# Hybrid layers that start their projections on the unnormed input, group sums between output tiles, and copied attention outputs

**Profiler page.** The page is one execution under the profiler, slowest core; times in us unless marked ns, Lnnn a source line. Parts: engine busy times, 40 slices in busy tenths (PEclk is TensorE's granted clock), DMA queues, the critical chain, the costliest instruction groups (busy, mean ns, idle before and its releaser), DMA issues.

```text
span 1138.2 us, 21392 instructions
## 1 busy us (share of the span) xinstructions
PE 1052.4 (92%) x8373; PEld 991.5 (87%) x8373; DVE 849.0 (75%) x1745; ACT 680.3 (60%) x1329; POOL 71.8 (6%) x92
## 2 busy tenths in 40 slices
PE   4999989699999999988899999998999998999996
PEld 3999867598999999877798999998988887898885
DVE  5998767668998897765658998887656666746664
ACT  5667664557555556665557655555647664647662
POOL 0000112212000001110103000000000001000001
PEclk9999989999999999998899999999999999999998
DMA  7454323236877764433235887765334324434300
GB/s 312 146 203 168 121 75 111 75 112 241 293 291 267 259 223 149 151 110 111 75 112 208 343 316 271 265 214 182 113 112 149 109 78 153 149 111 149 106 8 37
DMA packets 51091, 190.02 MB, mean 167 GB/s; under 512 B 3888, under 2 KB 28720, under 8 KB 30128
## 3 DMA queue, kind: packets, MB, share of 16 engines
q1 hardware_dynamic: 50992, 188.66, 46.4%
HBM read 187.59 MB, written 1.05 MB: 166 GB/s over the span
## 4 chain that ended last, share of the span: by engine, by line
PE 70%; issue 14%; DVE 10%; ACT 4%; POOL 2%; DMA 0%; POOLq 0%; ACTq 0%; DVEq 0%
PE bank L640 68%; DVE w_lo L1639 3%; PE bank L1042 1%; ACT w_hi L1148 1%; DVE arena L1896 1%; POOL arena L2292 1%; POOL arena L2283 1%; DVE arena L2251 1%; DVE h_lo L1671 1%; DVE sq L1645 1%; DVE h_lo L1653 1%; ACT arena L1414 0%; DVE xT L2255 0%; DMA xT<-x 0%; DVE arena L1872 0%
## 5 line engine op out<-in xcount | busy, mean ns | idle before, releaser
L640 PE MATMUL bank<-h_hi,w_hi 128*128 128x256 f32 x1544 | 445.2, 288 | 9.7 <-ACT h_hi L1166 8.3
L640 PE MATMUL bank<-h_hi,w_lo 128*128 128x256 f32 x1544 | 439.2, 284 | 9.5 <-DVE w_lo L1639 9.5
L640 PE MATMUL bank<-h_lo,w_hi 128*128 128x256 f32 x1544 | 439.9, 285 | 1.1 <-DVE h_lo L1671 0.9
L1639 DVE TENSOR_TENSOR w_lo<-raw_sb,w_hi 128x1024 fp32r<-128x1024 f32 (+1 forms) x297 | 360.0, 1222 | 91.5 <-ACT w_hi L1148 90.9
L1148 ACT ACTIVATE w_hi<-raw_sb 128x1024 fp32r<-128x1024 f32 (+1 forms) x297 | 309.6, 1051 | 74.5 <-PE bank L640 74.4
L640 PEld LDWEIGHTS bank<-h_hi,w_hi 128*128 128x128 f32 x1544 | 296.4, 192 | 25.0 <-issue 19.6
L640 PEld LDWEIGHTS bank<-h_hi,w_lo 128*128 128x128 f32 x1544 | 296.2, 192 | 10.2 <-DVE w_lo L1639 10.2
L640 PEld LDWEIGHTS bank<-h_lo,w_hi 128*128 128x128 f32 x1544 | 296.0, 192 | 2.0 <-DVE h_lo L1671 1.3
L640 PE MATMUL bank<-g_hi,w_hi 128*128 128x256 f32 x672 | 193.6, 288 | 16.6 <-DVE g_lo L1692 7.6
L640 PE MATMUL bank<-g_hi,w_lo 128*128 128x256 f32 x672 | 191.4, 285 | 0.0
L640 PE MATMUL bank<-g_lo,w_hi 128*128 128x256 f32 x672 | 191.4, 285 | 0.0
(11 more groups left out here) (193 smaller groups left out, 1171.9 us busy)
## 6 DMA issues: line engine op xcount, KB each, us to landing
raw_sb<-w_up SPq DMA_DIRECT2D x44, 1024.0 KB, 4.8
arena<-w_ada SPq DMA_DIRECT2D x24, 1024.0 KB, 6.5
raw_sb<-w_down SPq DMA_DIRECT2D x22, 1024.0 KB, 4.9
raw_sb<-w_ssd_in SPq DMA_DIRECT2D x20, 1024.0 KB, 4.8
raw_sb<-w_qz SPq DMA_DIRECT2D x20, 1024.0 KB, 4.8
raw_sb<-w_ssd_out SPq DMA_DIRECT2D x8, 1024.0 KB, 4.8
raw_sb<-w_attn_in SPq DMA_DIRECT2D x8, 1024.0 KB, 4.8
raw_sb<-w_out SPq DMA_DIRECT2D x32, 256.0 KB, 3.6
```

The costliest lines, as they stand in the source:

```text
L640: return pe.matmul(out, lhsT, rhs, start=start, stop=stop, skip_group_check=True)
L1639: dve.tensor_tensor(lo_of(v), raw_of(v), hi_of(v).bitcast(F32), ALU.subtract).then_inc(sem("wlo"), 1)
```

**Old kernel.**

| | before |
|---|---|
| median of 3 runs | 1139.09 us (1137.38 to 1141.79) |
| the profiled execution | 1139.51 us |
| its span | 1138.2 us |
| mean granted TensorE clock | 0.977 of full speed |
| TensorE busy | 1052.4 us (92%) |
| VectorE busy | 849.0 us (75%) |
| ScalarE busy | 680.3 us (60%) |
| GpSimd busy | 71.8 us (6%) |
| chain that ended last | TensorE 70%, issue 14%, VectorE 10%, ScalarE 4%, GpSimd 2% |

**Reference program.**

```python
def rmsnorm(x, g):
    y = x * lax.rsqrt(jnp.mean(x * x, axis=-1, keepdims=True) + EPS)
    return y * g
...
# SSD mixer: norm over each of four groups of y * silu(z), then the output product
yg = rmsnorm((y * jax.nn.silu(z)).reshape(b, s, G, -1), 1.0).reshape(b, s, -1) * norm_g
return yg @ out_w
...
# attention: per head, after softmax and values
o = rmsnorm(o, subln_g) * (1.0 - lambda_init)
return o.reshape(b, s, -1) @ out_w
...
# hybrid mixer, twice: the projections are u = h @ w_in, with h = rmsnorm(x, g_pre) * (1 + scale) + shift,
# where scale, shift and the gate of the output come from silu(c) @ w_ada + b_ada
(qm, km, vm, zm, qn, kc, vc, ks, vs, kw, vw, gl, zn) = jnp.split(u, offs, axis=-1)
```

**Modification.** There are three parts, and at the very start VectorE splits the first weights ahead of the first norm.

- Hybrid layers: the first seven projected tiles (four of k and v, three of q) use `x * g` without 1/rms. The shift is carried along as two extra columns of the operand (a high and a low part), so a tile has 258 columns. VectorE multiplies each result by 1/rms out of PSUM and ScalarE adds the shift's product. While they run, VectorE norms all eight input tiles and both engines split them again for the remaining tiles. GpSimd now adds the squares, and three q tiles that stood between the later compression steps now stand ahead of them.
- SSD mixer: the sum of squares of a group is placed between the two tiles of its step, or ahead of both, and the output operands are split one head earlier.
- Attention: ScalarE copies each head's values out of PSUM, the next head's values wait for the square and not for the normed output, and VectorE does one projected item earlier than the head's output.

```diff
...
+HS = S + 2
...
-GROUP_SUM_AT = {11: 0, 18: 1, 27: 2}
+GROUP_SUM_AT = {11: (0, 1), 17: (1, 1), 27: (2, 0)}
+
+
+def core_steps():
+
+
+    steps = {at: [(what, 2 * n), (what, 2 * n + 1)] for at, what, n in CORE_FILL}
+    for at, (g, behind) in GROUP_SUM_AT.items():
+        steps[at].insert(behind, ("sum", g))
+    return steps
+
+
+CORE_STEPS = core_steps()
...
         plan += [(f"w_kv{n}", i, 2, KD * P) for i in range(2)]
+        plan += [(f"w_qz{n}", i, 2, KD * P) for i in (0, 1)]
         plan += [(f"w_vsg{n}", 0, 2, KD // 2 * VSG)]
-        plan += [(f"w_qz{n}", i, 2, KD * P) for i in (0, 1, 8, 9)]
+        plan += [(f"w_qz{n}", i, 2, KD * P) for i in (8, 9)]
...
-BURST = "VVVVVV--"
 STEADY = "GGGGGGG-"
-NORM_ADDS = ("GVGVGVV-", STEADY, STEADY, STEADY, BURST, "--------")
-
-LATE = (N_FFN0, N_MIX1, N_FFN1)
+NORM_ADDS = ("GVGVGVV-", STEADY, STEADY, STEADY, STEADY, "GGGGGG--")
+
+LATE = (N_FFN0, N_MIX1, N_FFN1, N_HYB0, N_HYB1)
 
 
 OPERAND_SETS = [(N_MIX0, True), (N_FFN0, False), (N_FFN0, True), (N_MIX1, False), (N_FFN1, False), (N_FFN1, True),
-                (N_HYB0, True), (N_HYB1, True)]
+                (N_HYB0, False), (N_HYB0, True), (N_HYB1, False), (N_HYB1, True)]
...
+                        mm(out[:, 0:width], wh, operand(k, 0, width), k == 0, False)
                         if made is not None:
                             pe.wait_ge(sem("hlo"), operands(*made, k))
-                        mm(out, wh, tile(h_lo, k), False, False)
+                        mm(out[:, 0:S], wh, tile(h_lo, k), False, False)
                         if k == 0:
                             pe.wait_ge(sem("wlo"), u + 1)
-                        last = mm(out, wl, tile(h_hi, k), False, k == KD - 1)
+                        last = mm(out[:, 0:width], wl, operand(k, 0, width), False, k == KD - 1)
                         if k == KD - 1:
                             last.then_inc(sem("unit"), 1)
                         elif freed:
-                            last.then_inc(sem("hfree"), 1)
+                            last.then_inc(sem(freed), 1)
...
-                    for at, what, n in CORE_FILL:
-                        if at != h:
-                            continue
-                        for k in (2 * n, 2 * n + 1):
-                            if what == "z":
-                                m = CONV_TILES + k
-                                project([UNIT_OF["w_ssd_in", m]], [ring(("in", m))[:, 0:S]])
-                            else:
-                                if k == 0:
-                                    accumulators("ssd")
-                                out_step(UNIT_OF["w_ssd_out", k], k, k % GU_SLOTS, k == 0)
-                    if h in GROUP_SUM_AT:
-                        group_sum(GROUP_SUM_AT[h])
+                    for what, k in CORE_STEPS.get(h, ()):
+                        if what == "z":
+                            m = CONV_TILES + k
+                            project([UNIT_OF["w_ssd_in", m]], [ring(("in", m))[:, 0:S]])
+                        elif what == "out":
+                            if k == 0:
+                                accumulators("ssd")
+                            out_step(UNIT_OF["w_ssd_out", k], k, k % GU_SLOTS, k == 0)
+                        else:
+                            group_sum(k)
...
                     if h:
-                        pe.wait_ge(sem("ao"), h)
+                        pe.wait_ge(sem("aosq"), h)
...
             def hybrid_projections(layer):
-                norm_sum(N_HYB0 + layer)
-                u0 = UNIT_OF[f"w_kv{layer}", 0]
-                project([u0, u0 + 1, u0 + 2], [ring(("kv", layer, m))[:, 0:S] for m in range(3)], (N_HYB0 + layer, True))
-                project([u0 + 3], [ring(("kv", layer, 3))[:, 0:S]])
+                def first(tiles, made=None, freed=None):
+                    project([UNIT_OF[f"w_{what}{layer}", m] for what, m in tiles],
+                            [ring((what, layer, m))[:, 0:HS] for what, m in tiles], made, freed, HS)
+
+                n = N_HYB0 + layer
+                pe.wait_ge(*lay("shift", layer, 2))
+                first(FIRST_H[0:3], (n, False))
+                norm_sum(n)
+                for t in FIRST_H[3:]:
+                    first([t], None, "hfreeh" if t == FIRST_H[-1] else None)
+                project([UNIT_OF[f"w_qz{layer}", 3]], [ring(("qz", layer, 3))[:, 0:S]], (n, True))
...
+            def shift(layer):
+
+                act.wait_ge(*lay("adaf", layer, 3))
+                at = layer * 3 * KD
+                act.activation(h_hi.rearrange("p (k s) -> p k s", s=HS)[:, :, S:S + 1], mod_sb[:, at:at + KD].unsqueeze(2),
+                               ACT.Copy).then_inc(sem("shift"), 1)
+
+            def square(n, m):
+
+                act.activation(operand(m), tile(xT, m), ACT.Identity, bias=0.0, scale=gain(n, m)).then_inc(sem("hhi"), 1)
+                act.activation(tile(sq, m), tile(xT, m), ACT.Square).then_inc(sem("sq"), 1)
 
             def residual_square(n, m):
                 act.wait_ge(sem("res"), KD * (n - 1) + m + 1)
-                if n in LATE:
-                    act.activation(tile(h_hi, m), tile(xT, m), ACT.Identity, bias=0.0, scale=gain(n, m)).then_inc(sem("hhi"), 1)
-                act.activation(tile(sq, m), tile(xT, m), ACT.Square).then_inc(sem("sq"), 1)
+                square(n, m)
+
...
-                    for at, what, n in CORE_FILL:
-                        if at == h + 1 and what == "out":
-                            out_split(2 * n)
-                            out_split(2 * n + 1)
+                    for what, k in CORE_STEPS.get(h + 2, ()):
+                        if what == "out":
+                            out_split(k)
                     if i == GROUP_HEADS - AHEAD - 1 and g + 1 < SSD_GROUPS:
                         open_group(g + 1)
                     if h + AHEAD < SSD_HEADS:
                         decays(h + AHEAD)
                     if h and h % 2 == 0:
-                        square(h // 2 - 1)
+                        gated_square(h // 2 - 1)
                     if h in SILU_AT:
                         silu_group(SILU_AT[h])
-                    if h - 1 in GROUP_SUM_AT:
-                        group_norm(GROUP_SUM_AT[h - 1])
-                    for at, what, n in CORE_FILL:
-                        if at == h:
-                            for k in (2 * n, 2 * n + 1):
-                                u = UNIT_OF["w_ssd_in", CONV_TILES + k] if what == "z" else UNIT_OF["w_ssd_out", k]
-                                ahead(u + LEAD)
-                                if what == "z":
-                                    z_tile(k)
+                    for what, k in CORE_STEPS.get(h, ()):
...
                     act.wait_ge(sem("aval"), h + 1)
                     if h >= 2:
                         act.wait_ge(sem("aosum"), h - 1)
+                        act.wait_ge(sem("ao"), h - 1)
+                    act.activation(o_raw[h % 2], bank[3][:, 0:S], ACT.Copy).then_inc(sem("araw"), 1)
                     act.activation(o_sq[h % 2], bank[3][:, 0:S], ACT.Square).then_inc(sem("aosq"), 1)
...
             def hybrid_projections(layer):
-                mod = mod_sb[:, layer * 3 * KD:(layer + 1) * 3 * KD]
-                norm(N_HYB0 + layer, lambda k: mod[:, k:k + 1])
+                n = N_HYB0 + layer
+
+                def unit(what, m):
+                    return UNIT_OF[f"w_{what}{layer}", m]
+
+                ahead(unit("kv", 2) + LEAD)
+                norm_root(n)
+                ahead(unit("kv", 3) + LEAD)
                 for m in range(4):
-                    u = UNIT_OF[f"w_kv{layer}", m]
-                    ahead(u + LEAD)
-                    if m >= 2:
-                        act.wait_ge(sem("unit"), u + 1)
-                        for g in range(2):
-                            for half in range(2):
-                                act.activation(kd_sb[half * HD:(half + 1) * HD, m - 2, g, :],
-                                               bank[RING["kv", layer, m][0]][g * HD:(g + 1) * HD, 0:S],
-                                               ACT.Copy).then_inc(sem("kvA"), 1)
-                u = UNIT_OF[f"w_vsg{layer}", 1]
-                ahead(u + LEAD)
-                act.wait_ge(sem("unit"), u + 1)
+                    act.wait_ge(*lay("eup", layer, m + 1))
+                    act.activation(first_h[m], first_h[m], ACT.Identity, bias=first_b[:, m:m + 1]).then_inc(sem("evb"), 1)
+                ahead(unit("qz", 1) + LEAD)
+                normed_operands(n, "xnh", "hfreeh", layer, unit("qz", 2))
+                for m in range(3):
+                    act.wait_ge(*lay("eup", layer, 4 + m + 1))
+                    act.activation(tile(qn_sb, m), first_h[4 + m], ACT.Identity, bias=first_b[:, 4 + m:5 + m],
+                                   scale=HD ** -0.5).then_inc(sem("qz"), 1)
+                ahead(unit("qz", 3) + LEAD)
+                q_evict(layer, 3)
```

(154 more changed lines are left out.)

97 lines of the change are left out of this document (58 added, 39 removed).

**Estimate beforehand.** TensorE, busy 92% of the span, was taken as the bound, so its waits count. The terms 5.5 + 7 + 4 + 7 - 4 + 1 = 20.5 us gave 1118.5 us, predicted as 1119 us with a range of 1109 to 1131 us.

**Effect.** New time over old: 0.972, so faster.

The change makes the kernel faster: 1107.18 us median of 4 runs (1104.51 to 1110.13) against 1138.41 us (1137.38 to 1141.79) before, a ratio of 0.972 with a 95% interval of 0.9691 to 0.975. The profiled executions lie a little further apart: their spans are 1138.2 and 1102.9 us, 35.3 us; that of the changed kernel was its fastest.

A forecast was written before the change was run, and what follows sets the result against it.

The forecast's parts named there:

- TensorE bounds the kernel, and its waits are what counts: Whole kernel: TensorE, busy 92% of the span, is the bound, so the time in which it waits counts.
- A clock that dips less gives back 1 us: TensorE's granted clock, 0.89 in the first hybrid's window, dips less after the change: 1 us gained.
- Attention, 5.5 us of TensorE's 9.8 us of waits for normed outputs: Attention: value bank free after ScalarE's copy and square, softmax chain the next limit; 5.5 of 9.8 us saved.
- SSD, 7 us for earlier group sums: SSD mixer: earlier sums remove most of the longest low-part wait, 6.0 us, and half that for decays: 7 us.
- First hybrid, 4 us for tiles that no longer wait for the norm: First hybrid, 15 us from 785 us on: unnormed tiles fill most of TensorE's 4.7 us idle, gaining 4 us.
- Second hybrid, 7 us: Second hybrid's start: three tiles follow the residual at VectorE's pace; 72 matmuls end near 969, not 977 us: 7 us.
- A charge of 4 us for VectorE's added work and the thinned-out compression steps: Hybrids: VectorE gets some 8 us more per layer and fewer tiles lie between compression steps; 4 us lost.
- The rival, that the hybrids would starve for over 10 us each and bring 1147 us: Hybrids: VectorE's added work and thinned compression starve TensorE over 10 us each; about 1147 us; chance of slower 0.06.

**Why the prediction was right in kind and too small.**

The kernel went from 1138.4 to 1107.2 us, by 31.2 us. The forecast of 20.5 us was the sum of 5.5 us for attention, 7 us for the SSD mixer, 4 and 7 us for the two hybrids and 1 us for the clock, less a charge of 4 us for added work.

The main cause of the 31.2 us is that TensorE no longer stands still as long at the seams of the SSD scan, of attention and of the hybrid layers: its idle time fell by 23.1 us in the profiled executions, where all of the forecast's terms but the clock's come to 19.5 us. The rest goes with the clock, granted more fully in attention and the first hybrid: 12.2 us of busy time in the profiled executions, and some 8 us of the medians (31.2 less 23.1, an estimate). The step that failed is the clock's term of 1 us. Undone one by one, the parts cost 15.2 us (hybrids), 9.3 us (SSD), 8.4 us (attention) and 3.7 us (early split of the first weights, not certain); this is more than 31.2 us together, so the single figures are good to a few us only.

- **TensorE bounds the kernel, and its waits are what counts: right.** The change added about 10 us of VectorE and 9 us of ScalarE work (849.0 to 858.8 us, 680.3 to 689.5 us), and the kernel became faster by 31.2 us.

- **"A clock that dips less gives back 1 us": the term that failed.** TensorE's busy time fell by 12.2 us. In attention alone the stretch went from 152.6 to 144.6 us, idle time fell by 2.7 us (15.5 to 12.8) and busy time by 5.3 us (137.1 to 131.8), the clock going from 0.96 to 1.00. With the attention part undone the clock in it was 0.94 and the stretch 153.1 us; with only the wait for the normed output put back, 0.91 and 169.2 us; in six traces with the bank released early it was 0.99 or 1.00. In the first hybrid busy time fell from 160.4 us to between 156.5 and 159.3 us in seven traces. I had read the clock of one window of the first hybrid and had not asked the same of attention (0.96), though its clock was in the profile before. The SSD scan's rise from 0.95 to 1.00 is not shown to come from the change: three other traces of the same changed code have 0.96 there. The Trainium skill says in "TensorE: Matmul & The Clock Gate", Part 1 ("What's actually happening"), that the throttled state is the default and that activity releases it. The traces here agree: with a 2.8 us pause ahead of the second hybrid's first projections filled by extra matmuls, the clock of the 10 us that hold it was 1.00 and not 0.66.

- **Attention, 5.5 us of TensorE's 9.8 us of waits for normed outputs: the direction right, the size of the saved wait too high.** The 9.8 us did go, but unnamed waits rose from 1.6 to 7.0 us, so that only 2.7 us of idle time were saved; shorter pauses at full clock gave the rest. The release of the bank by ScalarE's copy and square gives what is seen: with VectorE's old order and the early release the kernel took 1108.1 us and the stretch 143.8 us, against 1107.2 and 144.6 us. The copy and the new order without the early release cost: 1132.4 us, against 1115.6 us with the whole attention part undone.

- **SSD, 7 us for earlier group sums: right for the scan, the start left out.** The waits for decays and for low parts of the output operands fell by 2.8 and 5.1 us, while waits for VectorE's step that adds the skip term to a head pair's output, and so frees its bank, rose from 1.4 to 3.4 us. With the SSD part undone idle time in the stage was 6.9 us higher, as forecast, and the kernel 9.3 us slower; the 2.4 us between them are within what the same code of this stage moves between traces (234.4 to 237.6 us). The sum had no term for VectorE's split of the first weights ahead of the first norm, although 5.5 us of TensorE's waits for weights' low parts stood there. Without this split idle time was 3.2 us higher and the kernel 3.7 us slower, not certain against its noise.

- **First hybrid, 4 us for tiles that no longer wait for the norm: too low.** TensorE's wait of 3.6 us for the normed operands there is gone; the stage shrank by 9.5 us, of which 5.7 us are idle time (12.1 to 6.4) and 3.8 us busy time at 1.00 instead of 0.98. The window of 15 us that I read, with 4.7 us of idle, gave nearly the idle part; of its clock, 0.89, I made the 1 us.

- **Second hybrid, 7 us: too high, and a bound left out.** I let VectorE's 1.2 us per input tile end the first three tiles, 11.1 us behind the first output, and looked no further. The stage gave 4.6 us. In the trace after the change GpSimd adds the squares, once it has done its share of the residual, and the sum of squares on TensorE, which stands behind the three tiles, needs the result. GpSimd's line of that timeline (start, us, instruction), and then TensorE's:

```profile
935.51 5.46 POOL L2383 TENSOR_TENSOR sq<-sq 128x256 f32<-128x256 f32 x5
```

```profile
941.34 1.46 PE L666 MATMUL bank<-sq,ones 128*128 128x256 f32 x6
```

  GpSimd ends at 940.97 us, the sum begins at 941.34 us, 14.1 us behind the first output of the stage. TensorE does not wait for it here, for it spent 6.8 us of these at half clock (0.66 over 10 us) and its three tiles ended no earlier. With the pause filled and no dip the tiles ended 11.6 us behind the first output, near the 11.1 us forecast, and TensorE then waited 2.3 us for GpSimd: the sum began 13.9 us behind it. The Trainium skill, in "GPSIMD Engine Reference", section "Engine selection", puts GpSimd at about half VectorE's speed for additions of two inputs; the traces agree: the profile after has 779 ns in the mean for an addition of squares on GpSimd, and VectorE took 0.42 us for one in the kernel before.

- **A charge of 4 us for VectorE's added work and the thinned-out compression steps: not there.** TensorE's wait for the compressed weights is 0.8 us in each hybrid before and after, that for the maxima of the scores 1.5 to 1.8 us, and the waits for VectorE's copies that feed the compression (1.5 and 2.0 us before) are gone. VectorE had 106.7 us of work in 172.5 us in the first hybrid; 4 us more of it found room.

The rival, that the hybrids would starve for over 10 us each and bring 1147 us, is refuted: with the hybrid part undone the kernel is slower (1122.4 us), and both hybrids shrank.

**What to carry to other kernels.**

Where TensorE bounds a kernel, price a removed pause at its length and also at what the granted clock shows around it. The length of the stage times (1 - clock) is about the most that this can give, and mostly more than it gave here: in attention 6.1 us against 5.3 us of busy time that came back, with the wait put back alone 15.2 against 8.7 us, and in the second hybrid (180.3 us at 0.97) 5.4 against 0.3 us. The clock's share counts only where TensorE ends the chain; behind a pause in which another engine is still late, a full clock only turns into a longer wait.

Compare idle time and busy time of a stage apart. Idle time repeated within 0.7 us between traces of the same code in the SSD stage and in attention; busy time moved by up to 3.9 us in one stage, with the place of the dips. A clock that differs in one trace is not yet an effect of the change.

An early release of a buffer and a reordering that leans on it are tested together and apart: here the second gave nothing with the first, and without it the kernel was 16.8 us slower (1132.4 against 1115.6 us) than with both undone.

**What was not expected of the hardware.**

- With TensorE's first work started earlier the clock dipped in all seven traces, at places that changed: 0.91 in the first 20 us in five of them and 1.00 in two, 0.96 or 0.98 in the next 90 us. With the later start it was 1.00 and 1.00 in both traces. Where the dip of the first 110 us was deeper (0.96), the clock behind 110 us was 0.99 or 1.00 and the stage shortest; where it was 0.98, the clock behind was 0.95 or 0.96.
- Identical code in the start and SSD mixer took 234.4 to 237.6 us in six traces; 3 us of a difference can come from work that no one touched.
